# Modulation products of a fused layer pair's feed-forward loop one turn sooner, and one half of a gate row broadcast ahead of the loop

## What was changed

One more pair of modulation units is multiplied ahead of the loop, before the first hidden products, and every turn of the loop works the pair that the next one worked; the last turn works none. GpSimd loads two units before its loop instead of in it. TensorE does two more reductions behind `down` 0 and none behind the loop. The first half of the gate row is broadcast and copied ahead of the loop, the second behind it.

```diff
-            return m % 8 if m < MOD_FRONT else m % 2
+            return m % 8 if m < MOD_FRONT + 2 else m % 2
...
             down(parts("dn", 0), True, False)
+            mod_units(MOD_FRONT, MOD_FRONT + 1)
             gate_up(3, 1)
+            broadcast_half(1, 0)
             with pe.Fori(2, PAIRS) as i:
...
-                    pe.wait_ge(mod_summed, 2 * i + (25 + n))
-                    mod_sum_over_partitions(n, [ps[:, BM, bass.ds(4 * i + (48 + 2 * n + b), 1)] for b in range(2)])
+                    pe.wait_ge(mod_summed, 2 * i + (27 + n))
+                    mod_sum_over_partitions(n, [ps[:, BM, bass.ds(4 * i + (52 + 2 * n + b), 1)] for b in range(2)])
...
-            broadcast_half(1, 0)
-            mod_units(46, 47)
             broadcast_half(1, 1)
             pe.wait_ge(hid_ready, FB)
...
                 split_hi(SPLIT0 + 3 + f)
+            act.wait_ge(gated, 4)
+            half_copy(1, 0, gate_halves[0])
             with act.Fori(1, PAIRS) as i:
...
-            act.wait_ge(gated, 4)
-            row_copy(1, gate_halves)
+            half_copy(1, 1, gate_halves[1])
...
-            with pool.Fori(1, PAIRS - 1) as i:
+            load_mod(MOD_FRONT + 2)
+            load_mod(MOD_FRONT + 3)
+            with pool.Fori(1, PAIRS - 2) as i:
                 split_lo(SPLIT0 + 5 - 3, i)
-                load_mod(28, i)
-                load_mod(29, i)
+                load_mod(30, i)
+                load_mod(31, i)
...
             split_lo(SPLIT0 + 2)
+            mod_units(MOD_FRONT, MOD_FRONT + 2)
             hidden(0)
             hidden(1)
...
-            with dve.Fori(1, PAIRS) as i:
+            def ffn_splits_and_hidden(i, products):
                 split_lo(SPLIT0 + 5 - 3, i)
                 dve.wait_ge(unit_done, 3 * i + (AT["dn", 0] - 3 + 1))
                 hidden(0, i)
+                products(i)
+                hidden(1, i)
+                split_lo(SPLIT0 + 6 - 3, i)
+                split_lo(SPLIT0 + 7 - 3, i)
...
+            with dve.Fori(1, PAIRS - 1) as i:
+                ffn_splits_and_hidden(i, second_mods)
+            ffn_splits_and_hidden(PAIRS - 1, lambda i: None)
```

More of the change, by code:

```diff
@@ L1382, in _ @@
             pool.dma_start(cut(areaA, 4096, 2048), band).then_inc(band_in, 16)
-            for u in range(AT["dn", PAIRS - 1], AT["qk2", 2]):
+            for u in range(AT["gu", 2 * PAIRS - 2], AT["qk2", 2]):
                 split_lo(u)
@@ L1773, in _, with second_mods @@
                 hidden(0, i)
-                dve.wait_ge(mod_used, 2 * i + 26)
+                products(i)
+                hidden(1, i)
+                split_lo(SPLIT0 + 6 - 3, i)
+                split_lo(SPLIT0 + 7 - 3, i)
+            def second_mods(i):
+                dve.wait_ge(mod_used, 2 * i + 28)
                 for n in range(2):
-                    dve.wait_ge(mod_in[n], 16 * i + (mod_arrived(26)[1]))
+                    dve.wait_ge(mod_in[n], 16 * i + (mod_arrived(28)[1]))
                 own = [0]
-                for ins in mod_products([mod_place(26), mod_place(27)], sum_place(MOD_FRONT), cols[:, 56:64],
+                for ins in mod_products([mod_place(28), mod_place(29)], sum_place(MOD_FRONT + 2), cols[:, 56:64],
                                         lambda n: dve.wait_ge(mod_step, 14 * i + (own[0] - n - 14))):
@@ L1782, in _ @@
                     own[0] += 1
-                hidden(1, i)
-                split_lo(SPLIT0 + 6 - 3, i)
-                split_lo(SPLIT0 + 7 - 3, i)
+            with dve.Fori(1, PAIRS - 1) as i:
+                ffn_splits_and_hidden(i, second_mods)
+            ffn_splits_and_hidden(PAIRS - 1, lambda i: None)
             modulation(24, 48)
```

## The computation

```python
h2 = rms_norm(x, g_pre_ffn) * (1 + scale2) + shift2
gt, up = jnp.split(h2 @ w_ffn_in, 2, axis=-1)
f = (jax.nn.silu(gt) * up) @ w_ffn_out
x = x + (gate2 * rms_norm(f, g_post_ffn)).astype(x.dtype)
...
mod = jnp.einsum('bd,de->be', jax.nn.silu(c), w_ada[l]) + b_ada[l]
sh1, sc1, g1, sh2, sc2, g2 = jnp.split(mod[:, None, :], N_MOD, axis=-1)
h = rmsnorm(x, norm1_g[l]) * (1.0 + sc1) + sh1
```

## The kernel as it stood

| what | value |
|---|---|
| time, median of 3 runs | 1299.93 us (1298.11 to 1300.15) |
| the profiled execution | 1297.16 us |
| its span in the profile | 1295.5 us |
| mean granted TensorE clock | 0.957 |
| share busy: PE, DVE, ACT, POOL | 87%, 65%, 35%, 32% |
| TensorE busy in 355 to 495 us, inside the loop | 140.0 of 140.0 us |
| VectorE busy there | 116.2 of 140.0 us |

### Its profile

The page is one execution under the profiler, slowest core; times in us unless marked ns, Lnnn a source line. Parts: engine busy times, 40 slices in busy tenths (PEclk is TensorE's granted clock), DMA queues, the critical chain, the costliest instruction groups (busy, mean ns, idle before and its releaser), DMA issues.

```text
span 1295.5 us, 14565 instructions
## 1 busy us (share of the span) xinstructions
PE 1133.1 (87%) x4566; PEld 738.3 (57%) x4566; DVE 843.0 (65%) x1927; ACT 459.4 (35%) x1090; POOL 411.1 (32%) x351
## 2 busy tenths in 40 slices
PE   4899988988999999799799999986887878877776
PEld 3688877855999998785565555532323323332222
DVE  6463328546688888663689684866758667586454
ACT  2114021105333334443444443343433434334344
POOL 0000000003345553220244555544344443444410
PEclk8899998998999999899899999989898897999998
DMA  9556554554377776264599999999999999999994
GB/s 383 224 195 255 200 227 195 176 218 169 152 292 324 299 280 266 95 260 195 214 377 411 421 422 421 421 421 421 421 422 421 421 421 422 420 421 421 422 420 188
DMA packets 57228, 413.06 MB, mean 319 GB/s; under 512 B 6480, under 2 KB 6480, under 8 KB 7120
## 3 DMA queue, kind: packets, MB, share of 16 engines
q0 software_dynamic: 42912, 311.97, 58.7%
q1 hardware_dynamic: 14112, 100.10, 19.8%
q10 hardware_dynamic: 144, 0.26, 0.1%
HBM read 411.26 MB, written 1.05 MB: 318 GB/s over the span
## 4 chain that ended last, share of the span: by engine, by line
PE 57%; DMA 28%; DVE 8%; ACT 3%; issue 2%; SPq 0%; POOL 0%; DVEq 0%; ACTq 0%
PE ps L978 14%; PE ps L450 13%; DMA ring<-in_experts,idx 9%; DMA areaB<-in_experts,idx 6%; PE ps L463 6%; PE ps L465 5%; PE ps L464 5%; DMA small<-in_experts,idx 3%; DMA spare<-in_experts,idx 3%; DMA hT<-in_experts,idx 3%; PE ps L696 2%; DMA areaB<-in_mod_w 2%; DMA gate_area<-in_experts,idx 2%; PE ps L889 2%; PE ps L548 1%
## 5 line engine op out<-in xcount | busy, mean ns | idle before, releaser
L1283 ACT ACTIVATE act<-now 128x1 f32<-128x1 f32 x256 | 50.9, 199 | 258.9 <-DVE now L2025 256.9
L978 PE MATMUL ps<-areaB,mod_sum 128*128 128x512 f32 x248 | 122.2, 623 | 22.3 <-ACT mod_sum L1290 22.1
L450 PE MATMUL ps<-hT,ring 128*128 128x256 f32 x608 | 137.7, 388 | 1.6 <-DMA ring<-in_stream 1.6
L450 PEld LDWEIGHTS ps<-hT,ring 128*128 128x128 f32 x608 | 117.5, 195 | 18.9 <-DMA ring<-in_stream 2.0
L463 PE MATMUL ps<-hT_h,w_lo 128*128 128x256 f32 x416 | 118.6, 285 | 5.0 <-POOL hT_l L1367 3.9
L1360 POOL TENSOR_TENSOR w_lo<-ring,w_hi 128x512 fp32r<-128x512 f32 x41 | 101.0, 2479 | 68.1 <-ACT w_hi L1073 67.9
L1519 DVE SCALAR_TENSOR_TENSOR mod_sum<-mod_ring,cols,mod_sum 128x256 f32<-128x256 f32 x294 | 119.2, 483 | 0.0
L465 PE MATMUL ps<-hT_h,w_hi 128*128 128x256 f32 x416 | 118.6, 285 | 0.0
L464 PE MATMUL ps<-hT_l,w_hi 128*128 128x256 f32 x416 | 117.7, 283 | 0.0
L978 PE MATMUL ps<-ring,mod_sum 128*128 128x512 f32 x204 | 100.3, 626 | 16.3 <-ACT mod_sum L1290 16.3
L1290 ACT ACTIVATE mod_sum<-small,act 128x128 f32<-128x128 f32 x256 | 102.8, 402 | 23.5 <-ACT act L1286 0.4
(11 more groups left out here) (366 smaller groups left out, 2145.2 us busy)
## 6 DMA issues: line engine op xcount, KB each, us to landing
ring<-in_stream SPq DMA_DIRECT2D x75, 1024.0 KB, 6.0
mod_ring<-in_mod_w POOLq DMA_DIRECT2D x40, 1024.0 KB, 6.8
gate_area<-in_mod_w SPq DMA_DIRECT2D x3, 1024.0 KB, 13.2
areaB<-in_mod_w SPq DMA_DIRECT2D x3, 1024.0 KB, 23.2
gate_area<-in_stream SPq DMA_DIRECT2D x3, 1024.0 KB, 11.6
mod_ring<-in_mod_w SPq DMA_DIRECT2D x2, 1024.0 KB, 5.9
mod_ring<-in_stream SPq DMA_DIRECT2D x2, 1024.0 KB, 10.6
small<-in_small SPq DMA_DIRECT2D x1, 1352.0 KB, 28.7
```

The lines of the kernel that those rows point to most:

```text
L450: last = mm(ps[:, bank, b * T:(b + 1) * T], w[:, at:at + P], rhs[:, k, :], start=(k == 0), stop=(k == KC - 1))
L978: last = mm(ps[:, B3 + 2 * t + b, :], spread_w[n // FEW % 2][:, n % FEW, :], row[ROW_OF[n]][:, D + 512 * b:D + 512 * b + 512], start=first ...
```

## On the chip

New time over old: 1.0076, so slower.

| what | before | after |
|---|---|---|
| time, median of 6 runs each | 1299.34 us | 1309.03 us (1307.29 to 1313.13) |
| ratio after to before, with 95% interval | | 1.0076 (1.0062 to 1.0091) |
| the profiled execution, its span | 1297.16, 1295.5 us | 1307.29, 1305.6 us |
| mean granted TensorE clock | 0.957 | 0.952 |

The account below looks back on a forecast made before the run. The prediction took TensorE as the bound in the feed-forward loop, so only its ends counted: head +11.8 us, tail -3.5 us, about +8.3 us in sum, giving 1308.2 us, range 1302.5 to 1312.5.

Parts of the forecast that it names:

- The loop itself buys nothing, only its ends count: Feed-forward loop: TensorE is busy throughout each turn of about 17.9 us, so moving products inside it gains nothing.
- The extra pair of products fits VectorE's idle time ahead of the loop: Ahead of the loop: about 6.2 us of extra products fit VectorE's idle 8.1 us before the first hidden product.
- TensorE pauses about 6.4 us behind gate_up(3): Ahead of the loop: TensorE waits about 6.4 us for copy, silu, rounding, low parts and hidden(0).
- The products then follow late, and down(1) waits some 1.8 us more for its low part: Loop's start: products follow only after the pause, so down(1) waits some 1.8 us more for its low part.
- The pause costs 1.8 us of clock: Behind the pause ahead of the loop: TensorE's lowered clock was put at 1.8 us of loss.
- 1.8 us of reductions and broadcast move ahead of the loop: Head of the loop: 1.8 us of TensorE work moved there from the tail adds to the head's loss.
- The head costs 11.8 us: Ahead of and entering the loop: about 10 us lost plus 1.8 us of moved work, +11.8 us.
- The tail gives back 3.5 us: Behind the loop: a last turn without products, less low clock and the following norm give back about 3.5 us.
- The rest shifts through: After the feed-forward: nothing later is tied to absolute time, so the sum of about +8.3 us carries to the end.
- The strongest way to the other side: Later expert stage, transfer-bound: absorbs the head's pause, leaving only the tail's gain, 1296.4 us; faster by over 0.2% got 0.06.

## Review

### Why the prediction was right

The forecast was 1308.2 us with 1302.5 to 1312.5; measured were 1309.03 us, 9.7 us more than the 1299.34 us of the kernel before. The forecast's own sum was 8.3 us more, counted from an earlier median of 1299.93 us, so part of the closeness of the two times is luck: the loss was 1.4 us larger than forecast.

The main cause is the place of one ScalarE instruction. The copy of the first half of the gate row waits for TensorE's broadcast, which comes only behind gate_up(3), the last gate_up ahead of TensorE's loop. In ScalarE's program that copy stands ahead of the silu and of the rounding of gu4's weights, which TensorE needs next (gu4 is the loop's first gate_up, down(1) the down behind it). With that copy alone moved behind ScalarE's work of the first turn, the kernel took 1299.41 us (ratio to before 1.0001, 0.9986 to 1.0016): the loss is gone, with the early products and TensorE's early broadcast left in. With the early broadcast and copy alone, and the products where they were, it took 1308.43 us (1.0086, 1.0056 to 1.0115). With the products alone it took 1299.21 us (1.0005, 0.9989 to 1.0021).

Point by point:

- *The loop itself buys nothing, only its ends count.* So it was: TensorE is busy in 140.00 of 140.00 us inside the loop after the change.
- *The extra pair of products fits VectorE's idle time ahead of the loop.* It did: VectorE's idle time before the first hidden product fell from 8.1 to 2.0 us, and ScalarE's silu there starts no later (328.6 us after, 328.9 before).
- *TensorE pauses about 6.4 us behind gate_up(3).* It was 6.03 us. The copy ran 18.2 us after ScalarE had finished its earlier work; then the rounding started 15.0 us later than before (351.84 against 336.86). The Trainium skill, TensorE: Matmul & The Clock Gate, Part 2, says that TensorE is the only engine that reorders, and then only its weight loads; ScalarE's 18.2 us behind one wait, with ready work standing behind it, agree.
- *The products then follow late, and down(1) waits some 1.8 us more for its low part.* It was 1.44 us, and GpSimd's low part ended 0.1 us before down(1) started.
- *The pause costs 1.8 us of clock.* This is the term that was mis-sized. The granted clock was 0.50 for 4 us behind the pause and gu4 took 7.66 us, where a gate_up of the loop takes 5.72. Then it was 0.62 in the 4.45 us behind the second gap, and down(1) took 7.2 instead of 5.6 us: this second dip was not in the forecast. In all it is 3.5 us in place of 1.8. That gu4's share is no cost of its own was seen with the pause filled with matmuls that nobody reads: gu4 ran at full clock, the second gap grew to 3.20 us, and the time was 1308.92 us. The forecast added the clock to the wait behind it, but gu4's share of the clock and that wait both run beside one chain, products, loads and low parts on VectorE and GpSimd. What the low clock cost beyond it is the 1.6 us of down(1). The Trainium skill, TensorE: Matmul & The Clock Gate, Part 1, says of this clock: "the default state is throttled, and activity releases the throttle"; the half clock right behind the 6.03 us of idleness, and 1.00 in the same place once that was filled, agree.
- *1.8 us of reductions and broadcast move ahead of the loop.* They took about 0.8 and 0.9 us.
- *The head costs 11.8 us.* The last gate_up of the loop ended 12.9 us later, counted from the first feed-forward matmul: 1.7 moved, 6.0 pause, 3.5 clock and 1.4 wait add up to 12.6.
- *The tail gives back 3.5 us.* From the end of the last gate_up to the first gate product (VectorE's multiply of the down's output by the gate row) it took 6.7 instead of 9.9 us, 3.2 less. The forecast had the last down start 4.7 us after the last gate_up before the change; the trace has 4.5, and 1.9 after. It put that down as the bound; it is VectorE now, with two low parts of the next layer (4.52 us) ahead of the gate product. Before, the gate product came 0.1 us behind ScalarE's first square of the down's output; now that square is through at 528.7 us and the product starts at 529.7, so by an estimate from these times VectorE took 0.9 us of the gain away.
- *The rest shifts through.* The first gate product was 9.7 us later, the span 10.1 us longer. The strongest way to the other side, that the transfer-bound expert stage takes the pause in, did not come about: from the first gate product to the end it took 775.3 us before and 775.9 us after.

What the change was after came only by both parts together: with the products alone, the tail took 9.3 us, since the second broadcast then waited 1.99 us for the copy of the first half and the clock was 0.61 in the 4 us behind that wait; with the broadcast alone it took 9.9 us, since the sums still held TensorE for 2.49 us. With both and the copy later it took 6.7 us. As 1.7 us of the same work moved ahead of the loop, the first gate product came only 1.4 us sooner than before the change. The median shows none of it, and in the one profiled execution the second layer lost 1.8 us again, with the clock at 0.50 where the kernel before had 1.00.

### What to carry to other kernels

On ScalarE an instruction that waited held up all that stood behind it: 18.23 us here, with a rounding behind it that ran 15.0 us sooner without it. Before such an instruction is put ahead of a loop, look at when its event comes and which instruction behind it another engine wants first; here one copy of 0.6 us, placed one loop turn too early, cost 10 us, and one turn later it cost nothing that could be measured. To see whether low clock behind a pause costs anything, look at what the next wait is for: if it is a chain on other engines that began with the pause, a faster TensorE only waits longer.

### What the runs showed of the hardware

The clock has two levels here, full and half; a value between them is a mean over a stretch.

- Gaps of TensorE with a dip behind them: 1.44 us, some 4.4 us after it had come back to full clock (0.62 in the next 4.45 us); 3.20 us, with no dip ahead of it (0.62 in the next 4.3 us); 1.99 us (0.61 in the next 4 us).
- The dip need not begin with the first matmul. Behind the 1.66 us of the kernel before, which ended at 512.98, the clock was 1.00 up to 515 and 0.56 from 515 to 518; behind the 1.44 us it was 1.00 for one us and then 0.51 for three.
- Gaps with full clock behind them: 0.99 us, in the same place as the 1.44 us, in the kernel with the early broadcast alone; 0.86 us behind the loop.
- The same wait can cost more or less clock. The change, the kernel with the filled pause and the one with the copy later all stood 7.07 or 7.08 us at the start of the second layer. From 5 to 8 us after the end of that wait the first two had 1.00 and the third had 0.50.
